# Pair 14's down projection ahead of pair 15's gate/up at the end of a two-block kernel

### What is the reference?

```
def hierarchical_moe(h, wg_router, bg_router, we_router, be_router, w_gate, w_up, w_down):
    ...
    for g in range(N_GROUPS):
        a = jnp.einsum('nd,edf->nef', hf, w_gate[g])
        b = jnp.einsum('nd,edf->nef', hf, w_up[g])
        hid = jax.nn.silu(a) * b * gates[:, g, :, None].astype(hf.dtype)
        out = out + jnp.einsum('nef,efd->nd', hid, w_down[g])
    return out.reshape(B, S, D)
```

### What does the change do?

Three things. The load order ends with g 14, g 14, d 13, d 14, g 15, g 15, d 15, and TensorE does down 14 ahead of gate/up 15; ScalarE's and VectorE's copies of pair 14's result move ahead of pair 15's SiLU and hidden step. The second gate/up part of pair 15 (k 4 to 7) comes as two DMAs of 1 MB, each with its own semaphore, and `gate_up` waits for the first ahead of k 4 and for the second ahead of k 6. The filler matmuls are gone.

```
-PARTS.append(("d", PAIRS - 1, 0))
+PARTS[-3:] = [("d", PAIRS - 2, 0), ("g", PAIRS - 1, 0), ("g", PAIRS - 1, 1), ("d", PAIRS - 1, 0)]
...
+        self.last_gate_up = ctx.enter_context(nc.semaphore("last_gate_up_half"))
...
+    def load_gate_up_halves(self, sp, i, pair, h):
+
+        src = self.dram["w_gu"][pair, :, h, :].rearrange("p (x k c) -> p x k c", x=2, c=2 * FF)
+        for half, loaded in enumerate((self.last_gate_up, self.place_in[i])):
+            rows = slice(2 * half, 2 * half + 2)
+            sp.dma_start(self.as_gate_up(i)[:, :, rows, :], src[:, :, rows, :]).then_inc(loaded, 16)
...
-        if kind == "g":
+        if kind == "g" and u == PAIRS - 1 and h:
+            self.load_gate_up_halves(sp, c % PLACES, u, h)
+        elif kind == "g":
...
-                if k % 4 == 0:
+                split = isinstance(u, int) and u == PAIRS - 1
+                if split and k == 4:
+                    pe.wait_ge(core.last_gate_up, 16)
+                elif k == (6 if split and k > 4 else k // 4 * 4):
                     pe.wait_ge(place_in[at[k // 4]], w[k // 4])
...
+            down_first(PAIRS - 2)
             gate_up_first(PAIRS - 1)
             turn_hidden(PAIRS - 1, (PAIRS - 1) % 2)
-            keep_on(core, pL[:, P:2 * P], 7)
-            down_first(PAIRS - 2)
             down_first(PAIRS - 1)
...
             u = first + n - 1
+            copy_y(u - 1, 0)
             silu(u, 1)
-            copy_y(u - 1, 0)
             copy_y(u, 1)
...
             u = first + n - 1
+            copy_y(u - 1, 0)
             hidden(u, 1)
             copy_hidden(u, 1)
-            copy_y(u - 1, 0)
             copy_y(u, 1)
```

### What did one profiled run look like?

The page is one execution under the profiler, slowest core; times in us unless marked ns, Lnnn a source line. Parts: engine busy times, 40 slices in busy tenths (PEclk is TensorE's granted clock), DMA queues, the critical chain, the costliest instruction groups (busy, mean ns, idle before and its releaser), DMA issues. The chain is left out here.

```text
span 1483.8 us, 15654 instructions
## 1 busy us (share of the span) xinstructions
PE 1401.5 (94%) x5612; PEld 833.3 (56%) x5612; DVE 888.6 (60%) x1951; ACT 427.9 (29%) x706; POOL 57.3 (4%) x114
## 2 busy tenths in 40 slices
PE   7999999999999989999999999998899798999886
PEld 3455555657567758888887444445485445333222
DVE  5567688898897947767476449965473424222111
ACT  2434444454445315101112233134413430000000
POOL 0000000000000000000000000000000001122211
PEclk9999999999999999999999999999999999999999
DMA  7031010122110124232233121001123658999995
GB/s 293 29 114 57 29 57 29 58 72 65 49 58 29 43 107 164 85 109 90 95 137 109 49 83 60 15 15 78 63 80 127 272 197 322 402 407 405 409 411 174
DMA packets 38972, 202.00 MB, mean 136 GB/s; under 512 B 6896, under 2 KB 8816, under 8 KB 32112
## 3 DMA queue, kind: packets, MB, share of 16 engines
q1 hardware_dynamic: 31600, 186.29, 33.2%
q0 software_dynamic: 4608, 8.40, 2.3%
q10 hardware_dynamic: 2688, 6.29, 1.1%
HBM read 196.77 MB, written 12.58 MB: 141 GB/s over the span
## 5 line engine op out<-in xcount | busy, mean ns | idle before, releaser
L565 PE MATMUL gla_proj<-hT,weight_slots 128*128 128x512 f32 x672 | 295.1, 592 | 1.9 <-DVE hT L1035 1.9
L565 PEld LDWEIGHTS gla_proj<-hT,weight_slots 128*128 128x128 f32 x672 | 125.1, 190 | 147.7 <-issue 146.9
L3328 PE MATMUL moe_banks<-weight_slots,moe_room 128*64 128x512 f32 x400 | 95.2, 626 | 14.9 <-DMA weight_slots<-in_w_gu 12.3
L2062 PE MATMUL mid_p_proj<-hT,weight_slots 128*128 128x512 f32 x208 | 93.0, 594 | 1.8 <-PEq L187 1.8
L3485 DVE SCALAR_TENSOR_TENSOR moe_room<-moe_banks,moe_kept,moe_room 128x256 f32<-128x256 f32 x16 | 7.7, 484 | 131.1 <-ACT moe_room L3440 131.1
L734 ACT ACTIVATE gla_level_decay<-gla_level_decay 128x1024 f32<-128x1024 f32 x56 | 59.1, 1055 | 49.5 <-DVE gla_level_decay L922 49.1
L3328 PEld LDWEIGHTS moe_banks<-weight_slots,moe_room 128*64 128x64 f32 x400 | 29.7, 143 | 71.8 <-issue 56.4
L2062 PEld LDWEIGHTS mid_p_proj<-hT,weight_slots 128*128 128x128 f32 x208 | 39.1, 190 | 52.1 <-issue 52.1
L692 ACT COPY gla_raw<-gla_proj 128x512 f32<-128x512 f32 x38 | 22.4, 589 | 137.5 <-PE gla_proj L565 137.5
L593 PEld LDWEIGHTS gla_level<-gla_level_q,gla_level_k 128*128 128x128 f32 x448 | 55.0, 192 | 8.4 <-issue 6.7
L593 PE MATMUL gla_level<-gla_level_q,gla_level_k 128*128 128x128 f32 x448 | 56.4, 275 | 0.9 <-DVE gla_level_k L933 0.9
(11 more groups left out here) (529 smaller groups left out, 2658.4 us busy)
## 6 DMA issues: line engine op xcount, KB each, us to landing
weight_slots<-in_w_gu SPq DMA_DIRECT2D x25, 2048.0 KB, 22.7
weight_slots<-in_w_gla SPq DMA_DIRECT2D x40, 512.0 KB, 3.6
weight_slots<-in_w_dn SPq DMA_DIRECT2D x10, 2048.0 KB, 28.8
weight_slots<-in_w_merge SPq DMA_DIRECT2D x32, 512.0 KB, 4.8
weight_slots<-in_w_out SPq DMA_DIRECT2D x16, 512.0 KB, 4.4
weight_slots<-in_w_v SPq DMA_DIRECT2D x3, 2048.0 KB, 7.4
hT<-in_w_gu SPq DMA_DIRECT2D x3, 2048.0 KB, 36.6
weight_slots<-in_w_u SPq DMA_DIRECT2D x8, 512.0 KB, 4.4
```

The source lines that it names most:

```text
L565: last = nc.tensor.matmul(pj[:, n % 2, :], lhsT, rhs, start=(k == 0), stop=(k == KT - 1))
L2062: last = nc.tensor.matmul(pw[:, n % 2, :], a, b, start=(k == 0), stop=(k == KT - 1))
L3328: last = nc.tensor.matmul(pG[rows, e, :], hgT[:, k, rows], core.as_gate_up(at[k // 4])[:, x, k % 4, :], start=(k == 0), stop=(k == KT - 1))
```

### How fast was the old version?

| what | us |
|---|---|
| median of three runs | 1493.5 |
| lowest, highest | 1487.17, 1494.14 |
| span of the profiled execution, first to last instruction | 1483.8 |
| TensorE busy in that span | 1401.5 |
| weight DMA queue, share of 16 engines over the span | 33.2% |

### Did it help?

The kernel needs nearly the same time, 0.41% more.

| | before | after |
|---|---|---|
| median of 13 runs, us | 1488.97 | 1494.62 |
| lowest, highest | 1486.27, 1494.14 | 1492.49, 1500.79 |
| span of the profiled execution | 1483.8 | 1499.0 |

The ratio is 1.0041, with a 95% interval of 1.0027 to 1.0055: slower by about 6 us. That is inside the half per cent that I called no change, and almost three times the 2 us that I had summed. The time of 1494.62 is near the forecast of 1495 partly by luck: with ten more runs the median of before fell by 4.5 us.

What follows compares the result with a forecast made beforehand. Late weights on the slowest DMA engines set the end. Of +0.3 to +2.3 us, +2.0 was taken: 1483.8 to 1485.8 profiled; the median, 9.7 higher, 1495.5, stated as 1495, range 1488 to 1498.5 (8 in 10).

Steps and rivals of the forecast that it cites:

- What bounds the end: Expert stage's end: weights landing late on one or two slow DMA engines set it; a scatter inside the stream costs 2.5 us.
- Down 14 and the first gate/up part: Last pairs on TensorE: down 14 runs from 1455.5 us, gate/up 15's first part from 1460.3, with no loss.
- The second part in two transfers: Gate/up 15, k 4 to 7: megabytes land at 1464.0 and 1467.7 us; split saves 1.8 us, shorter pieces cost 0 to 0.3.
- Scatter 14: GpSimd's store of pair 14, issued earlier at 1460.7 us: moves d 15's landing by up to 2.5 us; taken total +2.0.
- the upper bound: End of down 15 if scatter 14 delays d 15 by the full 2.5 us: 1477.2 us, +2.3 us.
- Fillers gone: TensorE's filler matmuls, 1.73 us in a wait for d 14 that outlasted them by 0.77: removing them is worth nothing.
- Rival B: TensorE's new waits in the last pair: clock falls there, 1.7 us at most on top of 2.0, median 1497.2; chance 0.13.
- A: End of the weight stream: scatter 14 falls behind the weights or costs them nothing; +0.3 or less, median 1493.8; chance 0.22.
- C: Last pair: slow engine not slow in other executions, TensorE sets the end; -0.9 to -1.7, median 1491.8 to 1492.6; chance 0.08.
- D: SyncE's last issue, d 15, ends after about 1470 us; end 10.8 us later, median 1504; chance 0.03.
- records at half pace: Sign in TensorE's trace: records of down 15 taking twice their time would mean the clock fell in the new waits.
- Down 15 never waiting for its weights: Sign in TensorE's trace: would mean that the slow engine isn't slow in other executions and TensorE sets the end.

### Why was the prediction right, and where its sum was wrong?

- **What bounds the end.** Right. The landings of the slowest engine set it in both kernels, and the 2.5 us for a scatter held within some 0.5 us: 2.4 and 2.6 in the slot of 13.5 (to 11.1 or 10.9), 2.5 for the last weights (18.6 to 21.1), 2.3 and 2.9 between the kernels with two, one and no scatter beside the split.
- **Down 14 and the first gate/up part.** Right: 1.3 and 6.2 from `turn_hidden` 14, forecast 1.3 and 6.1.
- **The second part in two transfers.** This is the step that failed. It kept the landing time of 1467.7 (13.5) for the new contents and gave the 4 KB pieces 0 to 0.3 us. They landed at 16.3. I had weighed the piece size by its own pace, which is indeed unchanged, and not by what it lets through from the other queue; and I moved scatter 14 without asking which of the three loads behind it would pay. The split was to save 1.8 us, and the megabyte that counts came 2.7 us later. At full clock the two together cost 1.1 us: an end at 24.1 with fillers, where 23.0 was forecast.
- **Scatter 14.** Priced rightly at 2.5 us, put in the wrong place. On d 15, with the split as I had it, it would have given the +2.3 of the upper bound. That the unsplit kernel with fillers shows +2.4 is luck: 1.8 of it would be there with the scatter away, most of it for want of the split, and only 0.6 is the scatter's. Ahead of gate/up 15's last megabyte it also delays SiLU, hidden, `turn_hidden` and down 15 behind it: with fillers +3.4.
- **Fillers gone, "worth nothing".** Wrong. Rival B had the mechanism and 1.7 us as its most; 0.13 was too little for it, and the size was 2.2 to 3.5 us, as the fall caught the last gate/up records as well as down 15. The wait ahead of it was 3.10 us, longer than the 2.0 I reckoned with, because of the step above; with scatter 14 late the waits there were 1.71 and 0.55 us and the clock stayed.
- **The other rivals.** A: no, the last weights moved by 2.8 us, to 21.4. C: no, the late weights are in every trace: where TensorE waits for the part in the second slot, it is released at 6.1 to 6.3. D: the last issue did end 22 us later (1444.7 + 18.3 = 1463.0 against 1440.8), 14 of them when counted from `turn_hidden` 14, and it did not matter, as its bytes were due 20 us after that.

The sum as it should have been: 0.5 us for the new order if the megabyte had been there at 13.6, 2.8 for its landing at 16.3 or 16.4 behind two scatters, together, but for rounding, the +3.4 of the kernel with fillers, where I had +2.0, and 2.2 to 3.5 for the clock. That is 5.6 to 6.9, against 5.6 us between the medians. My own test was that the prediction is wrong if the time moves by more than 4 us: it moved by more. The time fell into the stated range, but the sum was wrong by that test. The cost of the load order, which that test was to catch, is only part of it. Of my signs, records at half pace pointed to B, rightly. Down 15 never waiting for its weights was to point to C, wrongly: it was held up by the gate/up weights ahead of it. The chance of no change, 0.93, was too sure for a case whose interval touches 0.5%.

### What carries over to other kernels?

When a step is moved, ask for each DMA that it issues which loads are then in flight, and which of those is next awaited; a store that was harmless behind the stream took 2.3 to 2.9 us from the slowest engine within it. Cutting a load into small pieces to start earlier was good for 1.3 us here with no scatter beside it, and cost more than it gave beside two: price it together with what the other queue has to do at that time. Filler matmuls are to be priced by the wait that they stand in, and looked at again whenever waits move.

### What did the runs show of the hardware?

I had not expected that small pieces would leave the load as fast as it was (2.5 us per megabyte with and without the split) and still make it give up 5.2 us to the 16 rows of two scatters, some 2.7 more than whole rows did. The scatters in turn land in 9.0 instead of 12.1 and 10.3 us.

Nor does a wait of about 2 us decide about the clock by its length. A gate/up part of an earlier pair in the kernel before:

```profile
1409.48 5.35 PE L3328 MATMUL moe_banks<-weight_slots,moe_room 128*64 128x512 f32 x16 [1.94 <-DMA weight_slots<-in_w_gu]
```

And one in the kernel without scatters 13 and 14:

```profile
1414.87 3.65 PE L3342 MATMUL moe_banks<-weight_slots,moe_room 128*64 128x512 f32 x16 [2.56 <-DMA weight_slots<-in_w_gu]
```

Behind the shorter wait, 1.94 us, the 16 records took 1.7 us longer than behind the one of 2.56 us. The 2.32 us ahead of down 14 in the kernel before without fillers cost 1.7 us, and two executions of the changed kernel differed by 1.3 us in where the clock fell. The stretch of down 14 and 15 in the kernel before without fillers, with TensorE's busy time, the granted clock, DMA share and GB/s:

```profile
1469.00:1478.00 9.00, 8.78 (x32) 0.81 0.07 25
```

A mean of 0.81 is a mixture of its two levels, 1.2 and 2.4 GHz.
